# A two-stage hybrid mixer kernel: first stage without GpSimd arithmetic, one recurrent stream, re-listed items, rounded gate and up products

## The edit

- GpSimd does no arithmetic any more; it issues DMAs. The low parts of the weights, the sums of squared taps, the complex sums of the spectral products, and the elementwise part of the recurrence go to DVE. The scaling of the filter spectra is dropped there: the bias row is scaled by the norm and added to the first tap, and the inverse norms are applied once, at the core's own tokens (`kinv`).
- The butterflies of the real DFT use fewer and wider DVE instructions, through another order of rows.
- x comes token-major and first, is normalised with per-token scalars, and is transposed on PE. FNet is turned round: the DFT over the tokens is applied to normalised x for own tokens (`ga`, `gb`), then modulated, projected (`fp`) and transformed over channels (`fy`), all in the first stage; the `fn` units and their scratch go.
- Both directions of the recurrence are laid into one stream of 7 slots of 171 columns (1197), with weights by slot, in place of two runs of 1024; one scan takes both.
- The lists of both stages are new orders of the items, with reads and writes of an item apart (`blk` and `conv`, `Ve` and `Vem`), and loads of the second stage issued ahead of the end of the first.
- 40 of the 44 gate and up products of the FFN are made of rounded parts: the weight tile is split in ACT and DVE, and for each k one fp32r matmul of 342 columns and one of 256 takes the place of one fp32 matmul of 171.

```diff
-PAD_L = 2
-PAD_T = PAD_L + L + 2
+SLOTS = 7
+RUN = SLOTS * OWN
+PAIRS = -(-SLOTS // 2)
...
 def real_dft_even(o, z, temp, out):
@@ -66,44 +72,31 @@
     e, d = temp(0, 4), temp(4, 8)
     o.add(e, z(0, 4), z(4, 8))
     o.sub(d, z(0, 4), z(4, 8))
-    o.sub(out("re4"), temp(0), temp(2))
-    o.sub(out("im4"), temp(3), temp(1))
+    o.sub(out("re4", "im4"), temp(0, 4, 3), temp(2, 0, -1))
     o.add(temp(8, 10), temp(0, 2), temp(2, 4))
     o.sub(temp(10), temp(5), temp(7))
-    o.add(temp(11), temp(5), temp(7))
+    o.mul_sub(temp(11), temp(5), -1.0, temp(7))
     o.add(out("re0"), temp(8), temp(9))
     o.sub(out("re8"), temp(8), temp(9))
-    o.mul_add(out("re2"), temp(10), COS[2], temp(4))
-    o.mul_add(out("re6"), temp(10), -COS[2], temp(4))
-    o.mul_add(out("im6"), temp(11), -COS[2], temp(6))
-    o.mul_sub(out("im2"), temp(11), -COS[2], temp(6))
+    o.mul_add(out("re2", "im6"), temp(10, 12), COS[2], temp(4, 7, 2))
+    o.mul_add(out("re6", "im2"), temp(10, 12), -COS[2], temp(4, 7, 2))
 def real_dft_odd(o, z, temp, out):
+    u1_v1, u2_v2, u3_v3 = temp(0, 4, 3), temp(1, 5, 3), temp(2, 6, 3)
+    x, y = out("re1", "im5"), temp(6, 10)
     o.sub(temp(0, 3), z(1, 4), z(7, 4, -1))
-    o.add(temp(3, 6), z(1, 4), z(7, 4, -1))
-    u = [None, temp(0), temp(1), temp(2)]
-    v = [None, temp(3), temp(4), temp(5)]
-    o.mul_add(temp(6), u[2], COS[2], z(0))
-    o.mul_add(temp(7), u[2], -COS[2], z(0))
-    o.mul(temp(8), u[3], COS[3])
-    o.mul(temp(9), u[3], -COS[1])
-    o.mul_add(temp(8), u[1], COS[1], temp(8))
-    o.mul_add(temp(9), u[1], COS[3], temp(9))
-    o.add(out("re1"), temp(6), temp(8))
-    o.sub(out("re7"), temp(6), temp(8))
-    o.add(out("re3"), temp(7), temp(9))
-    o.sub(out("re5"), temp(7), temp(9))
-    o.mul_add(temp(6), v[2], SIN[2], z(4))
-    o.mul_sub(temp(7), v[2], SIN[2], z(4))
-    o.mul(temp(8), v[3], -SIN[3])
-    o.mul(temp(9), v[3], SIN[1])
-    o.mul_add(temp(8), v[1], -SIN[1], temp(8))
-    o.mul_add(temp(9), v[1], -SIN[3], temp(9))
-    o.sub(out("im1"), temp(8), temp(6))
-    o.add(out("im7"), temp(8), temp(6))
-    o.sub(out("im3"), temp(9), temp(7))
-    o.add(out("im5"), temp(9), temp(7))
+    o.mul_sub(temp(5), z(3), -1.0, z(5))
+    o.add(temp(3, 5), z(1, 3), z(7, 5, -1))
+    o.mul(temp(6, 10, 3), u3_v3, COS[3])
+    o.mul(temp(7, 9), u3_v3, -COS[1])
+    o.mul_add(out("re1", "im1", 2), u2_v2, COS[2], z(0, 5, 4))
+    o.mul_add(temp(6, 10, 3), u1_v1, COS[1], temp(6, 10, 3))
+    o.mul_add(temp(7, 9), u1_v1, COS[3], temp(7, 9))
+    o.mul_add(out("re3", "im5", 2), u2_v2, -COS[2], z(0, 5, 4))
+    o.settle()
+    o.sub(out("re7", "im3"), x, y)
+    o.add(x, x, y)
...
+    s = [("xn", 0)]
+    beside = {0: [("f0", 0), ("f0a", 0)], 1: [("crow", 0), ("f0r", 0), ("f0r", 1)],
+              2: [("f0r", 2), ("f0r", 3), ("f0r", 4), ("f0s", 0)], 3: [("f1", 0)], 4: [("ada", 0, 0)],
+              5: [("f1r", 0), ("f1r", 1)], 6: [("ada", 0, 1), ("f1r", 2)], 7: [("f1r", 3), ("f1r", 4), ("ada", 0, 2)]}
+    for j in range(NL):
+        s += ([("xn", j + 1)] if j + 1 < NL else []) + [("xt", j)] + beside[j] + [("ga", j)]
+    s += [("gb", 4), ("f1s", 0), ("ada", 0, 3), ("gb", 5), ("ada", 0, 4), ("ada", 0, 5), ("gb", 6), ("ada", 0, 6)]
+    s += [("ada", 0, 7), ("w3", 0), ("w3l", 0), ("gb", 7), ("gs", 0)]
...
-            def split_low(s):
-                pool.wait_ge(whi_made, s + 1)
-                ptt(w_lo[s % 2][:], raw[TILE["split", s] % RAW][:], w_hi[s % 2][:].bitcast(F32),
-                    ALU.subtract).then_inc(wlo_made, 1)
...
-                    own(ptt(tap_sq[:, 0:4, :], tap_sq[:, 0:4, :], tap_sq[:, 4:8, :], ALU.add))
-                    own(ptt(tap_sq[:, 0:2, :], tap_sq[:, 0:2, :], tap_sq[:, 2:4, :], ALU.add))
...
-                        own(ptt(k, k, kscale[:, i // 4, :].unsqueeze(1).to_broadcast([P, len(bins), HC]), ALU.mult))
-                        if part == 0:
-                            bias = kbias[:, o, :]
-                            own(ptt(k, k, bias.unsqueeze(1).to_broadcast([P, len(bins), HC]), ALU.add))
...
-                        own.loose(ptt(spec[:, 2 * f, :], t1[:, 0, :], t2[:, 1, :], ALU.subtract))
-                        own(ptt(spec[:, 2 * f + 1, :], t1[:, 1, :], t2[:, 0, :], ALU.add))
...
-                        own.loose(ptt(i_b[d][:], i_b[d][:], xr[i % 2][:], ALU.mult))
...
+                if kind == "ga":
+                    if i == 0:
+                        pe.wait_ge(fn_in, 16)
+                    for k in range(4):
+                        ins = mm(OPEN.place(("G", k))[:, 0:2 * OWN], x_tok[:, i, k * P:(k + 1) * P], fn_t[:, i, :],
+                                 start=i == 0, stop=i == NL - 1)
+                        if i == NL - 1:
+                            ins.then_inc(OPEN.done_sem(("G", k)), 1)
+                if kind == "gb":
+                    OPEN.open(pe, ("G", i))
+                    for j in range(NL):
+                        ins = mm(OPEN.place(("G", i))[:, 0:2 * OWN], x_tok[:, j, i * P:(i + 1) * P], fn_t[:, j, :],
+                                 start=j == 0, stop=j == NL - 1)
+                    ins.then_inc(OPEN.done_sem(("G", i)), 1)
+                if kind == "fp":
+                    t = TILE["fn", i]
+                    raw_loaded(pe, t)
+                    if i == 0:
+                        pe.wait_ge(g_shifted, 1)
+                    OPEN.open(pe, ("fp", i))
+                    for k in range(KD):
+                        if i == 0:
+                            pe.wait_ge(g_scaled, k + 1)
+                        ins = mm(OPEN.place(("fp", i))[:, 0:2 * OWN], raw[t % RAW][:, k * P:(k + 1) * P], G[:, k, :],
+                                 start=k == 0, stop=k == KD - 1)
+                    ins.then_inc(OPEN.done_sem(("fp", i)), 1)
...
+                elif unit in GATED_AT:
+                    n = GATED_AT[unit]
+                    A.open(pe, unit)
+                    pe.wait_ge(flo_made, n + 1)
+                    if n == 0:
+                        pe.wait_ge(h2_low, KD)
+                    for k in range(KD):
+                        mm(A.place(unit)[:, 0:BOTH], f_hi[n % W_RING][:, k * P:(k + 1) * P], h2_parts[:, k, :], start=k == 0,
+                           stop=False, skip_group_check=True)
+                        ins = mm(A.place(unit)[:, 0:LOW], f_lo[n % W_RING][:, k * P:(k + 1) * P], h2_parts[:, k, 0:LOW],
+                                 start=False, stop=k == KD - 1, skip_group_check=True)
+                    ins.then_inc(A.done_sem(unit), 1)
...
+            def lay_stream(n):
+                act.wait_ge(xnew_in, 16 * (n + 1))
+                if n == 0:
+                    act.wait_ge(pad_set, 1)
+                else:
+                    act.wait_ge(xr_used, n)
+                own(fn(xr[:, 0:L], x_new[:], ACT.Copy))
+                own(fn(xr[:, bass.ds(turn, L)], x_new[:, ::-1], ACT.Copy))
+                own(fn(xr[:, bass.ds(head, OWN)], x_new[:, bass.ds(head, OWN)], ACT.Copy))
+                act.sem_inc(stream_made, 1)
...
+            def high_part(n):
+                raw_loaded(act, TILE[GATED[n]])
+                if n >= W_RING:
+                    A.filled(act, GATED[n - W_RING])
+                fn(f_hi[n % W_RING][:], raw[TILE[GATED[n]] % RAW][:], ACT.Copy).then_inc(fhi_made, 1)
...
+                if kind == "xn":
+                    dve.wait_ge(xroot_made, i + 1)
+                    own(nc.vector.reciprocal(ssx[:, i:i + 1], ssx[:, i:i + 1]))
+                    ts(x_tok[:, i, :], x_tok[:, i, :], ssx[:, i:i + 1], None, ALU.mult).then_inc(x_normed, 1)
...
+                if kind == "brow":
+                    SMALL.taken(dve, ("nrm", i))
+                    dve.wait_ge(bias_in, 16 * (i + 1))
+                    own(tt(bias_row[:], bias_row[:], nrm[0:1, :], ALU.mult))
+                    s0 = taps[0:1, 0, 0, :]
+                    own(tt(s0, s0, bias_row[:], ALU.add))
+                    dve.sem_inc(nrm_used, 1)
...
+                if kind == "split":
+                    dve.wait_ge(whi_made, i + 1)
+                    tt(w_lo[i % 2][:], raw[TILE[kind, i] % RAW][:], w_hi[i % 2][:].bitcast(F32),
+                       ALU.subtract).then_inc(wlo_made, 1)
...
+                    own.loose(tt(spec[:, first:last_row + 1:4, :], temps[:, 0:2 * n:2, :], temps[:, 5:4 + 2 * n:2, :],
+                                 ALU.subtract))
+                    own(tt(spec[:, first + 1:last_row + 2:4, :], temps[:, 1:2 * n:2, :], temps[:, 4:3 + 2 * n:2, :],
+                           ALU.add))
...
+                    own(tt(i_b[:], i_b[:], xr[:, 0:RUN], ALU.mult))
+                    dve.sem_inc(xr_used, 1)
+                    dve.wait_ge(a_made, i + 1)
+                    stt(t_b[:], r_b[:], 1.0, t_b[:], ALU.add, ALU.mult).then_inc(m2_made, 1)
...
-                    for d in range(2):
-                        dve.wait_ge(b_made, 2 * i + d + 1)
-                        step = slice(None) if d == 0 else slice(None, None, -1)
```

(157 more changed lines are left out.)

1074 lines of the change are left out of this document (527 added, 547 removed), and 4 rows, old and new, of the table beside.

## What the kernel has to compute

```python
h = rmsnorm(x, n1) * (1 + sc1) + sh1            # sh, sc, g from silu(c) @ w_ada + b_ada
u_hy, u_fn, u_rx, u_ry, u_g = split(h @ w_in)   # 1536, 512, 1024, 1024, 3072 columns
y_a = hyena(u_hy) @ w_a      # short conv, then twice a long circular convolution by FFT
y_b = real(fft2(u_fn by token and by channel in groups of 128)) @ w_b
xr  = depthwise_conv4(u_rx)
for each direction (own weights):               # RG-LRU
    r = sigmoid(xr @ w_r + b_r); i = sigmoid(xr @ w_i + b_i)
    a = exp(-8 * r * softplus(-lam)); state = scan(a, sqrt(1 - a*a) * (i * xr))
y_c = ((h_f + h_b) * gelu(u_ry)) @ w_c
ga, gb, gc = sigmoid(u_g)
x = x + g1 * ((ga * y_a + gb * y_b + gc * y_c) @ w_o)
h = rmsnorm(x, n2) * (1 + sc2) + sh2
x = x + g2 * ((silu(h @ w_g) * (h @ w_u)) @ w_down)     # D_FF 2816
y = rmsnorm(x, final_g)
```

## Baseline

| what | before |
|---|---|
| time, median of 3 runs (lowest to highest) | 1090.01 us (1089.9 to 1092.97) |
| the profiled execution: its time, and the span of core 1, the slowest | 1090.59 us, 1088.8 us |
| spans of the eight cores | 1079.2 to 1088.8 us |
| granted clock of TensorE by core | 0.900 to 0.927 |
| busy on core 1: PE, PEld | 870.7 us, 730.9 us |
| busy on core 1: DVE, ACT, POOL | 762.2 us, 295.1 us, 438.9 us |
| chain that ended last, shares | DVE 55%, PE 26%, issue 5%, POOL 4%, DMA 4%, ACT 3% |
| HBM read and written by core 1 | 140.56 MB, 20.63 MB |

### Its profile

The page is one execution under the profiler, slowest core; times in us unless marked ns, Lnnn a source line. Parts: engine busy times, 40 slices in busy tenths (PEclk is TensorE's granted clock), DMA queues, the critical chain, the costliest instruction groups (busy, mean ns, idle before and its releaser), DMA issues.

```text
span 1088.8 us, 11665 instructions; the slowest of 8 cores (1079.2 to 1088.8 us)
## 1 busy us (share of the span) xinstructions
PE 870.7 (80%) x4356; PEld 730.9 (67%) x4356; DVE 762.2 (70%) x1044; ACT 295.1 (27%) x375; POOL 438.9 (40%) x339
## 2 busy tenths in 40 slices
PE   1208898697897598689697989789789898999993
PEld 0006586476695376568476777669467898999992
DVE  4999899999999999994764997869963622000002
ACT  4213321131232131121534362333637201000001
POOL 5656347476655555652244237282285200000000
PEclk9659698898898798899898989899899999999997
DMA  8375114425423433446861554226621565777773
GB/s 254 120 216 197 58 59 137 143 88 169 155 83 135 131 100 99 131 149 188 268 201 49 161 169 137 70 74 201 194 78 47 153 214 173 223 225 224 232 219 27
DMA packets 50556, 161.96 MB, mean 149 GB/s; under 512 B 6050, under 2 KB 10739, under 8 KB 49604
## 3 DMA queue, kind: packets, MB, share of 16 engines
q1 hardware_dynamic: 44596, 141.03, 43.3%
q0 software_dynamic: 5904, 20.19, 4.9%
HBM read 140.56 MB, written 20.63 MB: 148 GB/s over the span
## 4 chain that ended last, share of the span: by engine, by line
DVE 55%; PE 26%; issue 5%; POOL 4%; DMA 4%; ACT 3%; DVEq 1%; SPq 0%; ACTq 0%; POOLq 0%
PE ps L1025 15%; DVE raw L1471 7%; DVE ab L194 6%; DVE temps L191 5%; PE ps L1149 5%; DVE temps L194 4%; DVE temps L200 4%; DVE t_b L1612 3%; DMA raw<-in_weights 2%; DVE ab L191 2%; DVE temps L1543 2%; POOL i_b L916 2%; DVE temps L197 2%; DVE temps L1544 2%; DVE ab L200 1%
## 5 line engine op out<-in xcount | busy, mean ns | idle before, releaser
L926 PE MATMUL ps<-h_hi,w_hi 128*128 128x512 f32 x256 | 109.3, 427 | 69.8 <-DVE h_lo L1481 45.4
L926 PEld LDWEIGHTS ps<-h_hi,w_hi 128*128 128x128 f32 x256 | 51.8, 202 | 89.0 <-issue 71.2
L1025 PE MATMUL ps<-h,raw 128*128 128x171 f32 x704 | 107.8, 311 | 2.8 <-DVE h L1645 2.8
L1025 PEld LDWEIGHTS ps<-h,raw 128*128 128x128 f32 x704 | 105.2, 192 | 3.2 <-issue 3.0
L928 PE MATMUL ps<-h_hi,w_lo 128*128 128x512 f32 x256 | 105.9, 414 | 0.0
L927 PE MATMUL ps<-h_lo,w_hi 128*128 128x512 f32 x256 | 105.7, 413 | 0.0
L1660 DVE TENSOR_TENSOR acts<-acts,ps 128x171 f32<-128x171 f32 x22 | 7.3, 333 | 138.7 <-PE ps L1025 138.7
L1471 DVE SCALAR_TENSOR_TENSOR raw<-raw,c_row 128x1024 f32<-128x1024 f32 x48 | 96.8, 2057 | 3.1 <-DMA raw<-in_weights 2.0
L1025 PE MATMUL ps<-h_own,raw 128*128 128x171 f32 (+1 forms) x576 | 89.3, 317 | 8.8 <-DMA raw<-in_weights 5.4
L984 PE MATMUL ps<-ab,fwd 128*128 128x256 f32 x256 | 69.8, 434 | 33.1 <-DVE taps L1391 25.8
L1025 PEld LDWEIGHTS ps<-h_own,raw 128*128 128x128 f32 x576 | 88.3, 197 | 10.5 <-DMA raw<-in_weights 5.6
(11 more groups left out here) (223 smaller groups left out, 1934.3 us busy)
## 6 DMA issues: line engine op xcount, KB each, us to landing
raw<-in_weights SPq DMA_DIRECT2D x194, 512.0 KB, 4.6
k_in<-scratch_k_s SPq DMA_DIRECT2D x36, 256.0 KB, 5.2
scratch_u_s<-u_out POOLq DMA_DIRECT2D x16, 512.0 KB, 3.4
scratch_k_s<-kst POOLq DMA_DIRECT2D x32, 256.0 KB, 3.0
x_in<-in_x SPq DMA_DIRECT2D x8, 512.0 KB, 10.7
u_in<-scratch_u_s SPq DMA_DIRECT2D x8, 512.0 KB, 5.9
xr<-scratch_u_s SPq DMA_DIRECT2D x8, 512.0 KB, 4.2
decay<-in_decay SPq DMA_DIRECT2D x2, 1024.0 KB, 11.2
```

The lines of the kernel that those rows point to most:

```text
L926: mm(out, w_pair[0], x_pair[0], start=first, stop=False)
L1025: ins = mm(ring.place(u)[:, 0:width], w_at(k), x_at(k), start=k == 0, stop=k == count - 1)
```

## Forecast, written ahead of the run

The prediction took DVE, slowed by GpSimd's arithmetic, to bound the first stage and PE the FFN. It summed 1090 - 90 (first stage) - 50 (second stage) - 8 (FFN) = 942 us, 8 times in 10 between 898 and 1000 us.

## On the chip

The kernel now needs 16.5% less time.

The kernel takes 912.23 us (median of 10 runs; 1090.31 us before, 10 runs beside it), a ratio of 0.835 with a 95% interval of 0.8332 to 0.8369.

A forecast was written before the change was run, and what follows sets the result against it.

The forecast's parts named there:

- The main cause: First stage, DVE the bound: it loses time to GpSimd's (POOL's) arithmetic; the same 1024-column sum takes 1776 ns there, 1219 ns later.
- The modulation tile: First stage: without GpSimd's arithmetic a tile falls from 2057 ns to about 1.4 us, saving 48 x 0.65 = 31 us.
- The butterflies: First stage: shorter and fewer DVE operations, about 7 us a half against about 13; sixteen halves save about 95 us.
- What DVE took over, and the scaling gone: First stage: DVE gains low parts of weights (16 x 1.2 us) and sums of squared taps (about 20 us); spectra's scaling vanishes.
- The first stage's sum: Net of savings and work moved to DVE, the first stage ends some 85 to 95 us earlier, at about 420 us.
- PE as second bound: First stage: PE, with FNet moved in, gets close to being its second bound; no size of its own given.
- The second stage: Up to the last projection: handover, shorter gate products and FNet's leaving, against work DVE gains, give 50 us less.
- the gate products shrink from 4096 columns a block to 2394: Second stage: fewer gate columns a block, counted within the 50 us gain without a size of its own.
- The handover from the first stage to the second: DVE busy only 52 of 80 us, waiting for scratch, constants and weights; earlier loads and new order return about 20 us.
- FNet's leaving: Second stage: FNet moves out to the first stage, counted within the 50 us gain without a size of its own.
- The FFN: PE busy throughout: a product falls from 0.29 to about 0.26 us when rounded, 8 us over 320 products; weight stream must follow.
- The rival: DVE's lengths are not GpSimd's doing, moved work adds some 75 us, wider butterflies give little: about 1110 us; slower given 0.04.

## Looking back

### Why the prediction was right, and where its sizes were off

The forecast was 942 us (898 to 1000); the kernel takes 912.2 us (0.835 of before, 0.8332 to 0.8369), so 178 us were gained where 148 were forecast.

**The main cause: GpSimd's arithmetic had been stretching DVE in the first stage, where DVE was the bound; this is right, and it was undersized.** The forecast read it from one operation in two places (1776 ns in the first stage, 1219 ns in the second) and put the first stage at 85 to 95 us. It gained 122 of the 182 us between the two profiled spans (last projection block at 380.9 in place of 503.0 us). The chip shows the cause in both directions: with 121 us of GpSimd's work taken from the old kernel and nothing else, it went from 1086.0 to 1005.9 us (by the ratio some 76 us less); with 168 us of GpSimd reads that nobody waits for, put into the new kernel, it went from 910.1 us (its median in the runs that count for the ratio) to 965.1 us; with 96 us of GpSimd writes in their place it took 913.7 us. The convolution tap, which has an input in PSUM, stayed at 1283 ns throughout. The Trainium skill says in "SBUF — State Buffer", section "Who interferes with whom", that a DVE instruction with two SBUF inputs contends with a GpSimd instruction that reads SBUF and not with one that only writes, and that the one-input forms with a two-port mode contend with either. The runs agree: a two-input butterfly step of 512 columns took 688 ns alone, 977 ns with reads and 680 ns with writes, and TENSOR_SCALAR of 512 columns 422, 772 and 516 ns.

**The modulation tile: mis-sized.** The forecast put it at 1.4 us, for 31 us in all; it measured 1222 ns, and 40 us. The mean of 2057 ns in the old kernel stood for tiles of 1.16 to 5.50 us, and the old trace showed the cause in its opening: 3.35 us for each tile while GpSimd subtracted, and 1.21 us for each from 67 us on, when it had stopped. The term of 1.4 us had no row behind it. Another operation of 1024 columns, at 1219 ns in the second stage, pointed to the same length.

**The butterflies: somewhat low, and for partly the wrong reason.** "Shorter operations and fewer of them", 7 us for one half where it was 13, were to save 95 us; the first stage spends 118 us on sixteen halves where it spent 235, that is 7.4 for 14.7 us. But with the old, narrow butterflies put back into the new kernel it took 918.2 us, 8 us more (13 us by the ratios to the kernel before), with DVE busy 10 us more. The wider instructions are worth some 10 us at most; silence on GpSimd is worth the rest. The saving is 117 us where 95 were forecast. The rate behind the forecast, 1219 ns for 1024 columns, was the right one; the old cost of a half, 13 us, was low, and how much each of the two reasons gives was not said.

**What DVE took over, and the scaling gone.** Sixteen low parts at 1222 ns (19.4 us) and the sums of squares (some 20 us by the same rates) came as forecast. They are small against some 160 us of stretch that went: moving work onto the busiest engine paid because it ended a tax on all that this engine did. The first stage's sum was short in two places that partly cancel. DVE's busy time fell by 144 us and not by 86, with 9 us more from the modulation tile, 22 us more from the butterflies and the rest from smaller operations that the sum left out; and DVE sits idle 22 us longer in the new opening, which the sum did not have either.

**PE as second bound.** Forecast and seen: 125 of 135 us busy beside DVE's 126. In the run with GpSimd writes only, where PE's granted clock was 0.81 from 110 to 250 us, PE was busy 139.6 of 140 us and the last projection block came 9 us later. That taking more from DVE there would return little is likely, but no run shows it.

**The second stage: size about right (50 forecast, 58 measured), two of its reasons weak.** The step "the gate products shrink from 4096 columns a block to 2394" is wrong as a gain: with the columns issued again up to 4104 the kernel took 905.5 us, no more than the changed kernel's 910.1. PE had idle time there and, with more to do, was granted a higher clock. The handover from the first stage to the second, forecast at 20 us, gave 7 us by the times when its loads were made late again (916.8 us); by the ratios it is 16 us with an uncertainty of 28, so it is not resolved. The rest was not isolated by a run. The old trace shows what left:

```profile
DVE temps L1543 <- POOLq L896: 15.2, 19, 4.4
DVE t_b L1612 <- POOL i_b L916: 13.8, 4, 4.9
```

In the old second stage DVE waited 15 us for GpSimd's complex sums and 14 us for its recurrence products. Both waits have no counterpart now, and some 30 us of DVE's 288 us there were the same stretch. That these make up most of the 58 us is argued, not shown. The forecast named neither these waits nor the stretch as gains of this stage, and FNet's leaving, which it did name, was not run by itself. So that its 50 us came near 58 is in part luck.

**The FFN: mis-sized.** 8 us forecast; between the first gate product and the last down product the traces show 155.7 us before and 154.4 after, 1.3 us less. The forecast's own figures, 320 products at 0.29 and at 0.26 us, give 9.6 us and not 8. It took 0.26 us for one pair of rounded products of 342 and 256 columns, by the spacing of 0.11 us for 256. The pair takes 0.276 us (the spacing is 0.155 + 0.12 us), against 0.29 for the plain fp32 product, so a gate and an up unit with their down unit (`dn`) cost 6.74 us in place of 6.98: 0.24 us, 20 times, 4.8 us. Then DMA, ACT and DVE, now in a chain ahead of each product, once held PE up. In the chain of waits of the kernel after:

```profile
822.36 2.33 PE ps L1047 x16
824.71 6.10 DMA raw<-in_weights
830.84 1.07 ACT f_hi L1282
831.93 1.24 DVE f_lo L1680
833.30 0.40 PE ps L1058
837.97 2.32 PE ps L1047 x16
```

Two `dn` units stand 15.61 us apart here where two periods are 13.48: 2.1 us lost. That leaves 2.7 us of the 4.8; the other 1.4 us are not traced. The forecast's remark that the weight stream must follow was the right worry; its cost was left out of the sum.

**The rival** (1110 us, should DVE's lengths not be GpSimd's doing) was the right one to state: the run with GpSimd reads that nobody waits for, 55 us slower, decides against it.

### What to carry to other kernels

When one engine is the bound and its instructions of one form have different mean lengths in two stages, look at what the engine beside it does, and compare with a form that has an input elsewhere (here PSUM, 1283 ns in every run). Look at single instructions too, not only at the mean: here a mean of 2057 ns stood, among others, for tiles of 3.35 us beside GpSimd and 1.21 us without. Work given to GpSimd to relieve DVE can cost DVE more than it relieves: here 121 us of GpSimd's arithmetic, taken away, gave some 76 us, and what DVE took over in the first stage cost it some 40 us. And an engine that is busy for 0.88 of a stage is not shown to be its bound until work added to it makes the stage longer.

### What the runs showed of the hardware that was not expected

- GpSimd pays for the sharing as well. In the old kernel's opening its subtractions of 1024 columns took 3.31 us each beside the modulation tiles and 2.34 us at their shortest, and the tile took 3.35 us beside them and 1.21 us alone. In the run with idle reads a subtraction of 256 columns took 931 ns on average and 612 ns at its shortest.
- What a DVE instruction lost did not grow with its length. In the same run, from 120 to 400 us, groups of two-input operations of 512 columns grew by 110 to 354 ns (the step above by 289, from 688 to 977) and groups of 1024 columns by 38 to 340 ns (the modulation tile by 176, from 1222 to 1398). So the shorter operations mostly lost the larger share.
- Adding PE work did not lengthen the second stage and came with a higher granted clock: 0.94 to 0.98 and 0.95 to 1.00 in the windows from 450 to 550 and 550 to 650 us.
